# Attention loops written two units late, maximum scaled in the masking operation, and all low parts of expert down weights on VectorE

## The edit

In the three attention loops VectorE writes the output of unit u-2, not u-1, after it has masked unit u. The masking operation multiplies the logits by -scale and keeps a running minimum, which is the exponential's bias already, so that the separate multiplication by -scale goes. It then carries no link between the two calls of a unit. In "fox" the two forget-gate products accumulate into the logits' own bank instead of a second one, and VectorE's addition of mask and bias (128x384) goes. In the expert phases (not in "ff") GpSimd makes no low part of a down weight: VectorE makes both halves, in the last step of a unit with the low part of the hidden values between them.

```diff
-    def attention_vector(t, units, scale, mask_of, masked, nbias, sums, write):
+    def attention_vector(t, units, scale, mask, masked, nbias, sums, write):
         U0 = FIRST_U[t]
-        for u in range(units + 1):
+        for u in range(units + 2):
             if u < units:
                 V.wait_ge(sem("at_logits"), U0 + u + 1)
                 if u >= 2:
                     V.wait_ge(sem("at_probs"), U0 + u - 1)
                 z = psum[u % 2][:, 0:3 * P].rearrange("p (i s) -> p i s", i=3)
-                mask = mask_of(u)
                 for j, (a, b) in enumerate(((0, 1), (1, 3))):
-                    vlink(V.tensor_tensor_reduce(out=masked[:, u % 2, a:b, :], in0=z[:, a:b, :], in1=mask[:, a:b, :],
-                                                 scale=1.0, scalar=-3.0e38, op0=ALU.add, op1=ALU.max,
-                                                 accum_out=nbias[:, u, j:j + 1]))
-                vlink(V.tensor_scalar(nbias[:, u, :], nbias[:, u, :], -scale, None, ALU.mult), sem("at_masked"))
-            if u >= 1:
-                v = u - 1
+                    ins = V.tensor_tensor_reduce(out=masked[:, u % 2, a:b, :], in0=z[:, a:b, :], in1=mask[:, a:b, :],
+                                                 scale=-scale, scalar=3.0e38, op0=ALU.add, op1=ALU.min,
+                                                 accum_out=nbias[:, u, j:j + 1])
+                ins.then_inc(sem("at_masked"), 1)
+            if u >= 2:
+                v = u - 2
                 V.wait_ge(sem("at_outputs"), U0 + v + 1)
                 vlink(V.reciprocal(sums[:, v, :], sums[:, v, :]))
                 write(v, psum[4 + v % 2], sums[:, v, :], sem("at_written"))
...
         def fox_logits(u, bank):
-            if u >= 2:
-                pe.wait_ge(sem("fox_biased"), u - 1)
-            fb = psum[6 + u % 2]
-            for j, (a, b) in enumerate(((0, P), (P, 3 * P))):
-                nc.tensor.matmul(fb[:, a:b], fox_sum[0:FOX_H, j * P:(j + 1) * P], sel[0:FOX_H, u, 0:b - a],
-                                 start=True, stop=False)
-                last = nc.tensor.matmul(fb[:, a:b], sel[0:FOX_H, u, 0:P], fox_neg[0:FOX_H, 0:b - a],
-                                        start=False, stop=True)
-            last.then_inc(sem("fox_term"), 1)
             r = slice((u % 2) * 64, (u % 2) * 64 + 64)
             qq, kk = fox_q[r, u // 2, :], fox_k[r, u // 2, :]
-            nc.tensor.matmul(bank[:, 0:P], qq[:, 0:P], kk[:, 0:P], start=True, stop=True)
-            return nc.tensor.matmul(bank[:, P:3 * P], qq[:, P:S], kk, start=True, stop=True)
+            for j, (a, b) in enumerate(((0, P), (P, 3 * P))):
+                nc.tensor.matmul(bank[:, a:b], fox_sum[0:FOX_H, j * P:(j + 1) * P], sel[0:FOX_H, u, 0:b - a],
+                                 start=True, stop=False)
+                nc.tensor.matmul(bank[:, a:b], sel[0:FOX_H, u, 0:P], fox_neg[0:FOX_H, 0:b - a], start=False, stop=False)
+                last = nc.tensor.matmul(bank[:, a:b], qq[:, j * P:(j + 1) * P], kk[:, 0:b - a],
+                                        start=False, stop=True)
+            return last
...
     def ff_gpsimd(pool, t):
...
-        down_lo(make_step(t, 0, 0, 0))
         if t == "ff":
+            down_lo(make_step(t, 0, 0, 0))
             middle(pool, t, 0, step)
-        else:
-            units(pool, t, unit)
...
-    def down_lo_vector(dve, blk):
-        dve.wait_ge(sem("down_hi_ready"), DOWN_PIECES * blk["G"] + 1)
-        rest(dn_lo[:, 0, :], ffw_d[:, blk["slot"], 0, :], dn_hi[:, 0, :]).then_inc(sem("down_split0"), 1)
+    def down_lo_vector(dve, blk, fs=(0,)):
+        for f in fs:
+            dve.wait_ge(sem("down_hi_ready"), DOWN_PIECES * blk["G"] + f + 1)
+            rest(dn_lo[:, f, :], ffw_d[:, blk["slot"], f, :], dn_hi[:, f, :]).then_inc(sem(f"down_split{f}"), 1)
...
         # begin() of a unit in ff_vector
             gu_lo_vector(dve, following, (3,))
-            down_lo_vector(dve, st)
+            down_lo_vector(dve, st, (0, 1))
...
         # step() of a unit in ff_vector
                 down_lo_vector(dve, st)
+                if following is None:
+                    hidt_lo_vector(dve, st)
+                down_lo_vector(dve, st, (1,))
             last = middle(dve, t, u, step)
-            hidt_lo_vector(dve, last)
```

More of the change, by code:

```diff
@@ L562, in attention_tensor, with attention_scalar @@
                 last.then_inc(sem("at_outputs"), 1)
-    def attention_scalar(act, t, units, scale, masked, nbias, probs, sums, probsT):
+    def attention_scalar(act, t, units, masked, nbias, probs, sums, probsT):
         U0 = FIRST_U[t]
@@ L572, in attention_scalar @@
                     ins = nc.scalar.activation(probs[:, u % 2, a:b, :], masked[:, u % 2, a:b, :], ACT.Exp,
-                                               bias=nbias[:, u, j:j + 1], scale=scale, accum_out=sums[:, u, j:j + 1])
+                                               bias=nbias[:, u, j:j + 1], scale=-1.0, accum_out=sums[:, u, j:j + 1])
                 ins.then_inc(sem("at_probs"), 1)
@@ L1412, in step @@
                 down_lo(st)
[L1414 to L1417, removed]
         if t != "ff":
@@ L1888, in build @@
     sel = odd_mixT.rearrange("p k c t -> p (k c) t")
-    fox_bias = ca(2, 3, P)
     at_nbias, at_sums = tiny(16, 2), tiny(16, 2)
@@ L2000, in odd_scalar @@
         A.activation(f_e, f_e, ACT.Ln, bias=1.0).then_inc(sem("od_f_terms"), 1)
-        attention_scalar(act, "mla", MLA_H, MLA_K ** -0.5, at_masked, at_nbias, at_probs, at_sums, at_probsT)
-        attention_scalar(act, "fox", FOX_H, 1.0, at_masked, at_nbias[:, 8:], at_probs, at_sums[:, 8:], at_probsT)
+        attention_scalar(act, "mla", MLA_H, at_masked, at_nbias, at_probs, at_sums, at_probsT)
+        attention_scalar(act, "fox", FOX_H, at_masked, at_nbias[:, 8:], at_probs, at_sums[:, 8:], at_probsT)
         rsqrt_scalar(act, sq, T)
@@ L2081, in head_writer @@
             return write
-        attention_vector("mla", MLA_H, MLA_K ** -0.5, lambda u: mask_chunk, at_masked, at_nbias, at_sums,
+        attention_vector("mla", MLA_H, MLA_K ** -0.5, mask_chunk, at_masked, at_nbias, at_sums,
                          head_writer(0, V_DIM))
@@ L2086, in odd_vector @@
         vlink(V.tensor_scalar(fox_neg[0:FOX_H], fox_sum[0:FOX_H], -1.0, None, ALU.mult), sem("od_fsum_read"))
[L2088 to L2093, removed]
+        attention_vector("fox", FOX_H, 1.0, mask_causal, at_masked, at_nbias[:, 8:], at_sums[:, 8:],
                          head_writer(MLA_H * V_DIM, HD))
@@ L2264, in da_scalar @@
         rsqrt_scalar(act, da_ms_flat, T * 2 * MAPS)
-        attention_scalar(act, "dat", MAPS, HD ** -0.5, da_masked, at_nbias, da_probs, at_sums, da_probsT)
+        attention_scalar(act, "dat", MAPS, da_masked, at_nbias, da_probs, at_sums, da_probsT)
         rsqrt_scalar(act, da_hs_flat, T * DA_H)
@@ L2332, in write @@
                 vlink(V.scalar_tensor_tensor(out=dst, in0=dst, scalar=neg_lam, in1=da_first, op0=ALU.mult, op1=ALU.add))
-        attention_vector("dat", MAPS, HD ** -0.5, lambda u: mask_causal, da_masked, at_nbias, at_sums, write)
+        attention_vector("dat", MAPS, HD ** -0.5, mask_causal, da_masked, at_nbias, at_sums, write)
         for j in range(T):
```

## What the kernel has to compute

```python
def _mla_attention(q_nope, q_pe, k_nope, k_pe, v):      # 8 heads; mask by chunks of 64
    z = (q_nope @ k_nope.T + q_pe @ k_pe.T) * scale
    prob = softmax(where(allowed, z, -inf)); out = prob @ v

def _forgetting_attention(q, k, v, log_f):              # "fox", 8 heads; causal mask
    z = (q @ k.T) * scale + fh[t] - fh[s]               # fh = cumsum(log_f)
    prob = softmax(where(s <= t, z, -inf)); out = prob @ v

def _diff_attention(...):                               # "dat", 8 heads x 2 maps = 16 units
    p = softmax(where(s <= t, (q @ k.T) * scale, -inf))
    a = p[:, :, 0] - lam * p[:, :, 1]; out = a @ v

def _swiglu(h, w_gate, w_up, w_down):                   # of one expert
    return (silu(h @ w_gate) * (h @ w_up)) @ w_down     # m2: 8 experts, 1024 x 3584
```

## Baseline

| what | value |
|---|---|
| time, median of 3 runs | 2719.12 us (2718.46 to 2722.98) |
| profiled execution: time, and span of its trace | 2719.98 us, 2718.1 us |
| busy share of the span: TensorE, VectorE, ScalarE, GpSimd | 85%, 66%, 52%, 16% |
| "mla" loop: time from one unit's reciprocal (L600) to the next | 4.97 us (607.16 to 612.13) |
| "fox" loop: the same | 6.44 us (663.12 to 669.56) |
| TensorE's granted clock, 1502 to 1588 us ("dat") and 645 to 695 us ("fox") | 0.52, 0.50 |
| low part of half a down weight block, median: VectorE, GpSimd | 1.215 us, 2.867 us |
| expert step in m2, from one GpSimd operation to the next (2001.99 to 2010.58) | 8.59 us |

### One profiled run, no edit

The page is one execution under the profiler, slowest core; times in us unless marked ns, Lnnn a source line. Parts: engine busy times, 40 slices in busy tenths (PEclk is TensorE's granted clock), DMA queues, the critical chain, the costliest instruction groups (busy, mean ns, idle before and its releaser), DMA issues.

```text
span 2718.1 us, 31802 instructions
## 1 busy us (share of the span) xinstructions
PE 2321.4 (85%) x10078; PEld 1821.5 (67%) x10078; DVE 1805.2 (66%) x2294; ACT 1418.3 (52%) x1867; POOL 444.7 (16%) x195
## 2 busy tenths in 40 slices
PE   8868699678689868979975766999999999999998
PEld 7754577566477646458864535877777777777776
DVE  5552778642378754254456336989898989898896
ACT  4351466422156633034432214777777777777775
POOL 0000122000011200001100001323232323232222
PEclk9768699775779979989987577999999999999999
DMA  6302477230066634324524003979898989898985
GB/s 242 124 1 109 154 279 268 113 159 1 4 229 256 253 109 163 138 111 190 203 92 172 1 0 139 367 308 365 315 365 319 368 315 365 315 364 315 364 324 217
DMA packets 76215, 577.21 MB, mean 212 GB/s; under 512 B 8688, under 2 KB 8816, under 8 KB 12016
## 3 DMA queue, kind: packets, MB, share of 16 engines
q1 hardware_dynamic: 74560, 570.50, 53.9%
q0 software_dynamic: 1584, 5.77, 0.6%
HBM read 575.19 MB, written 1.05 MB: 212 GB/s over the span
## 4 chain that ended last, share of the span: by engine, by line
issue 44%; PE 34%; DVE 10%; POOL 8%; ACT 3%; POOLq 1%; DMA 0%; DVEq 0%; SPq 0%; ACTq 0%
POOL dn_lo L1407 8%; PE bank L412 7%; PE bank L414 6%; PE bank L413 6%; PE bank L512 6%; PE bank L560 1%; PE bank L552 1%; PE bank L499 1%; DVE arena L379 1%; ACT arena L572 1%; ACT L350 1%; DVE arena L593 1%; POOL tok_lo L1421 1%; PE bank L1959 0%; DVE small L367 0%
## 5 line engine op out<-in xcount | busy, mean ns | idle before, releaser
L1432 DVE TENSOR_TENSOR gu_lo<-ffw_gu,gu_hi 128x1024 fp32r<-128x1024 f32 x620 | 903.4, 1475 | 124.2 <-ACT gu_hi L1271 121.8
L1271 ACT CAST gu_hi<-ffw_gu 128x1024 fp32r<-128x1024 f32 x620 | 647.9, 1052 | 75.8 <-PE bank L414 75.6
L1407 POOL TENSOR_TENSOR dn_lo<-ffw_d,dn_hi 128x1024 fp32r<-128x1024 f32 x155 | 419.9, 2709 | 1218.7 <-ACT dn_hi L1279 1218.7
L412 PE MATMUL bank<-gu_hi,xg_lo 128*128 128x512 f32 x1152 | 463.3, 402 | 4.4 <-DVE xg_lo L1432 4.4
L414 PE MATMUL bank<-gu_hi,xg_hi 128*128 128x512 f32 x1152 | 452.4, 393 | 0.0
L413 PE MATMUL bank<-gu_lo,xg_hi 128*128 128x512 f32 x1152 | 451.9, 392 | 0.0
L1279 ACT CAST dn_hi<-ffw_d 128x1024 fp32r<-128x1024 f32 x310 | 325.1, 1055 | 144.1 <-PE bank L414 143.5
L412 PE MATMUL bank<-dn_hi,hidt_lo 128*128 128x512 f32 x664 | 280.8, 423 | 56.7 <-DVE hidt_lo L1432 44.1
L414 PE MATMUL bank<-dn_hi,hidt_hi 128*128 128x512 f32 x664 | 264.9, 399 | 0.0
L413 PE MATMUL bank<-dn_lo,hidt_hi 128*128 128x512 f32 x664 | 264.5, 398 | 0.0
L412 PEld LDWEIGHTS bank<-gu_hi,xg_lo 128*128 128x128 f32 x1152 | 218.3, 190 | 47.3 <-DVE xg_lo L1432 5.4
(11 more groups left out here) (394 smaller groups left out, 3033.5 us busy)
## 6 DMA issues: line engine op xcount, KB each, us to landing
ffw_gu<-in_gate_up_m SPq DMA_DIRECT2D x288, 1024.0 KB, 6.8
ffw_d<-in_down_m SPq DMA_DIRECT2D x144, 1024.0 KB, 6.5
pieces<-in_pieces SPq DMA_DIRECT2D x35, 2048.0 KB, 8.2
ffw_gu<-in_gate_up_ff SPq DMA_DIRECT2D x22, 1024.0 KB, 6.9
ffw_d<-in_down_ff SPq DMA_DIRECT2D x11, 1024.0 KB, 8.8
pieces<-in_pieces SPq DMA_DIRECT2D x6, 512.0 KB, 6.6
norm_vec<-in_ln_g POOLq DMA_DIRECT2D x4, 512.0 KB, 4.0
norm_vec<-in_ln_b POOLq DMA_DIRECT2D x4, 512.0 KB, 5.0
```

The costliest lines, as they stand in the source:

```text
L412: nc.tensor.matmul(bank, a_lo, b_hi, start=start, stop=False)
L1271: nc.scalar.copy(gu_hi[:, 2 * k:2 * k + 2, :], ffw_gu[:, blk["slot"], 2 * k:2 * k + 2, :])\
L1407: g.tensor_tensor(dn_lo[:, 1, :], ffw_d[:, blk["slot"], 1, :], dn_hi[:, 1, :].bitcast(F32), ALU.subtract)\
L1432: return V.tensor_tensor(out, x, hi.bitcast(F32), ALU.subtract)
```

## Forecast, written ahead of the run

The prediction took a ring of waits to bound the attention loops and TensorE the experts. Attention's 48 us plus the experts' 25 made 73, less 4 kept back for new waits: 2650 us, range 2627 to 2683.

## On the chip

The edit saved 3.9% of the run time.

The changed kernel takes 2612.78 us (2611.84 to 2612.92, 4 runs) against 2718.79 us of the kernel before in the same runs: ratio 0.961, 95% interval 0.960 to 0.962, so 106 us less. The forecast was 2650 us, with a range from 2627 to 2683: the sign was right, the gain larger than the range allows. The profiled execution has a span of 2610.9 us.

A forecast was written before the change was run, and what follows sets the result against it.

The forecast's parts named there:

- the steps: Expert phases: TensorE is the bound, busy 587 of 600 us, so a step gains at most a tenth of a microsecond.
- the clock: Expert phases: the forecast gave no gain from TensorE's clock; it mentioned the clock only for attention, left at 0.5.
- the passage between two experts: Expert units: earlier VectorE low parts and no 0.77 us GpSimd wait save 1.8 us in each of 16 units.
- strongest way to a slower kernel: Experts: if GpSimd does not slow VectorE, steps pass TensorE's 8.59 us by about 1, 112 us in m2; slower 0.04.
- a ring of waits: Attention loops: waits through VectorE's write, TensorE's turning and ScalarE's exponential set the period; a later write saves about 48 us.
- with the clock left at 0.5: Attention loops: the gain of about 48 us assumed that the clock stays at 0.5.
- The gain in "fox": "fox" loop: 1.1 us off a unit of 6.44, 9 us together, as four more products stay on TensorE.

## Looking back

### Why the prediction had the sign right and the gain too small

The time fell from 2718.8 to 2612.8 us for two reasons that add up. With VectorE making both low parts of the expert down weights, and nothing else changed, the kernel took 2657.4 us: 61 us less, where the prediction had 25. The changes in the attention loops gave the other 45 us, where it had 48, and with the write put back to one unit late 38 of them were lost (2651.0 us). So nearly the whole miss lies in the experts.

**The experts: two terms failed, the steps and the clock.** The prediction expected 25 us, nearly all from the passage between two experts, because TensorE was busy for 587 of 600 us and a step could therefore gain at most a tenth of a microsecond. That step of it failed: a step gained 0.19 us, 17 us in all. A TensorE row's busy time contains the tail of each product, 0.39 us where the next one starts after 0.23, so a short wait hardly shows as idle. Most steps took 8.6 us before, and 8.41 us is what a step takes without a wait, in the few such steps before and nearly all after. The wait came from one VectorE operation per step that ran beside GpSimd's: 2.63 us in place of 1.22, which brought the hidden values' low part to its product just too late (end 2006.27, product at 2006.40). In one unit of m2, 129.7 us before and 125.4 after, 11 ordinary steps gave 2.2 us, the first step 1.1 and the end 1.05.

That GpSimd's work is what slows VectorE was tested: with GpSimd subtracting data that nobody reads, once per step of m2, and everything else as in the changed kernel, the time rose from 2612.8 to 2749.6 us, and pairs of VectorE operations went from 2.35 to between 4.1 and 4.6 us. The prediction's strongest way to a slower kernel, that the slow operations had another cause, is ruled out by this. The Trainium skill says the same in "SBUF — State Buffer", section "Who interferes with whom": a VectorE instruction with two SBUF inputs contends with a GpSimd instruction that reads SBUF, and the later one waits for the whole of the other. The traces agree: beside a GpSimd operation that ended at 2004.86, a VectorE operation that began at 2003.31 ended at 2005.94, 1.08 us after it, a little under its usual 1.22, and so did all 102 VectorE operations of m2 that began while GpSimd's was running. GpSimd thus took nothing off VectorE: in 900 us of m2 VectorE spent 718 us on the weights' low parts with GpSimd's help and 723 us without it. (The 1 us a step that the prediction gave as the price of that way was also more than its own numbers give: 533 of 600 us is 7.6 us of VectorE a step, and 1.2 more make 8.85, only 0.26 past TensorE's 8.59.)

The passage itself was sized right in m2's later units, 2.15 us a unit for 1.8 expected: the 0.77 us wait for GpSimd went, and a wait of 2.26 us became 1.19. (16 such units make 29 us by the prediction's own 1.8, not its 25.) What it put at nothing is TensorE's clock at a passage. In m1 a wait of 2.22 us was followed by a granted clock of 0.62 (1 is 2.4 GHz), with eight products at 0.43 us in place of 0.23; after the change the wait is 1.07 us and the clock stays at 1.00:

```profile
831.50:836.00 4.50, 4.50 (x13) 3.59 (x14) 4.50 (x5) 1.04 (x1) 0.00 (x0) 0.62 0.88 371
```

```profile
793.50:797.00 3.50, 3.44 (x15) 2.87 (x16) 3.50 (x5) 1.78 (x3) 0.00 (x0) 1.00 1.01 426
```

These are the windows behind that wait in m1, before and after (window, busy TensorE, weight load, VectorE, ScalarE, GpSimd; clock, DMA). The first step of that unit went from 12.54 to 9.78 us, 1.15 of it the wait and 1.6 the clock. The same fall of the clock stands behind eight of the sixteen units' waits before (three in m0, three in m1, two in m2) and behind none after, so it is worth about 13 us, an estimate from eight times 1.6. Over all units the traces give 17 us to the ordinary steps and 44 to the passages, of which 13 are the clock's.

No run separates, within the 61 us, GpSimd's slowing of VectorE from the later arrival of its half. By the traces the 0.77 us at a unit's end is arrival, and the rest stands behind a slowed operation.

**The attention loops: the total was right by luck, because three errors cancelled.** The prediction had 48 us, with 12 from "mla", 9 from "fox" and 30 from "dat", which make 51 as they stand. From the first masking to the last reciprocal "mla" fell from 37.0 to 15.9 us, "fox" rose from 50.1 to 51.0, and "dat" fell from 83.7 to 57.1.

- The prediction saw a ring of waits: VectorE cannot mask the next unit before it has written the last output, that output stands on TensorE behind the turning of the unit just masked, and the turning waits for ScalarE's exponential. In "mla" and "dat" it was as described. With the write put back alone, "mla" took 4.58 us a unit in place of 1.88 and "dat" 5.04 in place of 3.69; without the ring TensorE is busy for 95% of the "dat" loop, so that it is bound by TensorE as forecast (3.5 us a unit).
- The clause "with the clock left at 0.5" failed for "mla". Its loop now runs at a granted clock of 1.00 (0.53 before, and 0.60 with the write put back), and TensorE's work in it fell from 25.4 to 14.4 us busy, so about 11 of its 21 us are the clock's, an estimate from these two busy times.
- The gain in "fox" did not exist. TensorE was busy for 47.2 of 51.0 us there already, so there was no ring to break, and a unit got longer, 7.02 us for 6.44, because the diff alternates products over 8 and over 64 rows. With the four products over 8 rows put first, in the same bank, a unit took 6.43 us and the kernel 2606.9 (one run). That is the unit of the kernel before again, so the later write, the lighter masking and the dropped addition gave "fox" nothing.

### What to carry to other kernels

Before giving a second engine part of another's work, look at how long the first engine's operations take beside it: here the helper cost VectorE as much time as it saved, and in the steps and passages where TensorE was waiting for it. A bound engine's busy share hides short waits when its rows overlap; compare the distance between its starts with the shortest one in the same trace. In a loop of several engines, look for a write of a result that stands in front of the next unit's first operation and can come a unit later, as here in two loops of three, and look at TensorE's clock before and after when its gaps close.

### What the runs showed of the hardware that was not expected

- TensorE loses time when products over few rows alternate with products over more: four products over 8 rows and two over 64 take 0.59 us less per unit when the changes of the row count are fewer by two (clock 0.50), about 0.29 us for each change.
- The clock did not follow the length of a wait alone. After a wait of 2.22 us in m1 the window has 0.62, and after waits of 2.23 to 2.28 us in the later passages of m2 it has 1.00. "mla" ran at 1.00 with TensorE busy for 89% of its window, "fox" and "dat" at 0.50 and 0.54 with 99% and 95%. What decides it was not tried.
- GpSimd suffers too: a 128x1024 subtraction of data that nobody reads, put on it once per step of m2 in the changed kernel, took 2.67 us in some steps and 5.08 in others, beside the same VectorE work.
